# Identity products ahead of the steps of layer 0 for which the plan has TensorE rest

## What was changed

`plan0` also returns `rest`: for every step T, S, K, O or R of TensorE that the plan begins more than 2 us after the end of TensorE's step before it, that many microseconds. Before such a step TensorE waits for its bank, and then multiplies the 128x128 identity by itself (bf16) into the bank's first 128 columns, once for each 0.07 us of the rest less 0.6 us. The step then goes on as before (its wait for its bank is already met), and its own products overwrite the bank. All other steps and engines are as they were.

```diff
@@ plan0
     assert len(done) == len(node)
+    begin = [done[("PE", e)] - node[("PE", e)][0] for e in out["PE"]]
+    rest = {e: t - done[("PE", f)] for f, e, t in zip(out["PE"], out["PE"][1:], begin[1:]) if e[0] in "TSKOR"}
+    out["rest"] = {e: t for e, t in rest.items() if t > 2.0}
     return out
@@ tensor_program
                     gate_row(c, hf, P[hf]).then_inc(*p_bc.up((1, c, hf)))
+
+            def keep_clock(e, us):
+
+                bank_free(e)
+                for _ in range(int((us - 0.6) / 0.07)):
+                    eng.matmul(bank0(e)[:, 0:128], lhsT=identb[:, :], rhs=identb[:, :], start=True, stop=True)
 
@@ tensor_program
             for e in plan["PE"]:
+                if e in plan["rest"]:
+                    keep_clock(e, plan["rest"][e])
                 if e[0] in kinds:
                     unit0(e)
                 else:
```

## The program it belongs to

```python
for l in range(DEPTH):
    h = rms_norm(x, norm_w[l]) * (1.0 + sc) + sh
    out = even_mixer(h, ...) if l % 2 == 0 else odd_mixer(h, ...)
    x = x + g * out
y = rms_norm(x, final_norm_w)

def even_mixer(h, ...):
    p = h @ w_in                                   # queries, gates, values
    # per direction, chunkwise: scan of log gates, q * exp(b), k * exp(-b)
    # o = mask(q k^T) v + q S_prev,   S = g S + k^T v
    o = group_rms_norm(o, gn_w) * silu(g)
    return o @ w_out
```

## Where the time went without the edit

| | us |
|---|---|
| median of 3 runs | 814.41 (813.53 to 827.71) |
| the profiled execution, its own time | 813.43 |
| span of its slowest core | 811.0 |
| spans of the eight cores | 805.2 to 811.1 |
| mean granted clock of TensorE, by core | 0.901 to 0.908 |
| TensorE busy with matmuls | 691.0 (85%) |
| ScalarE, VectorE, GpSimd busy | 508.5, 480.4, 267.3 |

### Profiler output for the unedited kernel

The page is one execution under the profiler, slowest core; times in us unless marked ns, Lnnn a source line. Parts: engine busy times, 40 slices in busy tenths (PEclk is TensorE's granted clock), DMA queues, the critical chain, the costliest instruction groups (busy, mean ns, idle before and its releaser), DMA issues.

```text
span 811.0 us, 14577 instructions; the slowest of 8 cores (805.2 to 811.1 us)
## 1 busy us (share of the span) xinstructions
PE 691.0 (85%) x4536; PEld 396.6 (49%) x4536; DVE 480.4 (59%) x801; ACT 508.5 (63%) x881; POOL 267.3 (33%) x307
## 2 busy tenths in 40 slices
PE   1038997499988879999999988999999999987894
PEld 0036653356554655464444445566466466443342
DVE  2315477677788767632556885275565566564397
ACT  3647998776888775354433554376676676665385
POOL 8000134454345532231152201214334424312174
PEclk9999996888999886769757998999999999996898
DMA  9999481913844304213349877754277447217134
GB/s 164 275 162 121 61 86 34 99 25 49 106 77 61 64 13 74 41 28 52 62 92 241 250 179 98 92 82 40 55 103 75 78 71 79 58 41 231 41 131 181
DMA packets 109722, 78.51 MB, mean 97 GB/s; under 512 B 50216, under 2 KB 102084, under 8 KB 109648
## 3 DMA queue, kind: packets, MB, share of 16 engines
q0 software_dynamic: 74048, 33.87, 38.2%
q1 hardware_dynamic: 35600, 43.72, 17.0%
HBM read 89.42 MB, written 22.02 MB: 137 GB/s over the span
## 4 chain that ended last, share of the span: by engine, by line
PE 65%; DVE 11%; DMA 8%; ACT 7%; issue 7%; POOL 1%; DVEq 0%; ACTq 0%; POOLq 0%; SPq 0%
PE P L786 15%; DMA mem<-ada_w 6%; PE P L959 5%; PE S L786 4%; PE O L786 4%; PE Y L786 2%; PE P L924 2%; PE S L802 2%; PE X L786 2%; PE O L1050 1%; PE O L802 1%; PE Y L1016 1%; DVE mem L1666 1%; DVE mem L1661 1%; DMA y<-mem 1%
## 5 line engine op out<-in xcount | busy, mean ns | idle before, releaser
L786 PE MATMUL P<-hT,mem 128*128 128x512 bf16 x728 | 173.4, 387 | 9.7 <-ACT mem L1299 7.2
L786 PEld LDWEIGHTS P<-hT,mem 128*128 128x128 bf16 x728 | 71.0, 100 | 92.8 <-issue 20.7
L1949 POOL TENSOR_TENSOR mem<-mem 128x512 bf16<-128x512 f32 x24 | 27.7, 1155 | 146.4 <-ACT mem L1338 146.4
L1146 ACT ACTIVATE mem<-mem 128x1024 bf16<-128x1024 f32 x30 | 31.7, 1056 | 36.1 <-DVE mem L1651 25.9
L1917 POOL TENSOR_TENSOR ogT<-ogT,mem 128x512 bf16<-128x512 bf16 x24 | 30.8, 1285 | 64.6 <-ACT mem L1261 63.8
L1558 DVE TENSOR_TENSOR_SCAN mem<-consts_sb,mem 128x516 f32<-128x516 f32 x36 | 48.6, 1350 | 3.7
L1859 POOL TENSOR_TENSOR xe<-mem,zero 128x8 f32<-128x8 f32 x36 | 15.0, 420 | 101.5 <-DVE mem L1558 101.3
L1692 DVE TENSOR_TENSOR mem<-P,mem 128x512 bf16<-128x512 f32 x32 | 21.9, 683 | 41.5 <-PE P L786 41.5
L959 PE MATMUL P<-mem,hT 128*128 128x256 bf16 x384 | 45.3, 273 | 0.2 <-DVE mem L1695 0.2
L1714 DVE TENSOR_TENSOR mem<-S,mem 128x512 bf16<-128x512 f32 x48 | 32.7, 684 | 18.4 <-PE S L1028 18.4
L786 PE MATMUL S<-hT,mem 128*128 128x512 bf16 x152 | 40.7, 420 | 0.0
(11 more groups left out here) (378 smaller groups left out, 1722.6 us busy)
## 6 DMA issues: line engine op xcount, KB each, us to landing
mem<-ada_w POOLq DMA_DIRECT2D x12, 1024.0 KB, 15.4
mem<-x SPq DMA_DIRECT2D x24, 512.0 KB, 11.8
y<-mem SPq DMA_DIRECT2D x15, 512.0 KB, 3.8
mem<-w_in_odd POOLq DMA_DIRECT2D x24, 256.0 KB, 8.1
mem<-w_in_even POOLq DMA_DIRECT2D x21, 256.0 KB, 10.8
st_r<-mem SPq DMA_DIRECT2D x16, 256.0 KB, 4.3
mem<-w_in_even POOLq DMA_DIRECT2D x6, 512.0 KB, 12.0
hT<-y SPq DMA_DIRECT2D x6, 512.0 KB, 8.6
```

Source lines behind the costliest of these rows:

```text
L786: mm = eng.matmul(bank[:, :], lhsT=W[:, kc, c0:c0 + 128], rhs=hT[:, kc, tok0:tok0 + 512], start=kc == 0, stop=kc == 7)
L1146: eng.activation(out=junk, in_=src, func=AF.Square, accum_out=stat[:, b:b + 1]).then_inc(*line_.up(key + ("sq",)))
L1949: eng.tensor_tensor(out=rs1, in0=r1, in1=sg1[:, p * 512:(p + 1) * 512], op=ALU.mult).then_inc(*g_w.up((h, p)))
```

## A guess before measuring

TensorE, ScalarE and VectorE were taken to set layer 0's pace in turns. Products costing 20 us, less 9 us of clock given back, left TensorE 11 us later; about half absorbed, +4 us at the end: 818 us, range 806 to 832.

## On the chip

Slower: a run takes 1.4% more time than it did.

| | before | after |
|---|---|---|
| ratio of the time | 1 | 1.0137, interval 1.0106 to 1.0168 |
| the profiled execution, its own time, us | 813.43 | 822.80 |
| span of the slowest core, us | 811.1 | 820.3 |
| spans of the eight cores, us | 805.2 to 811.1 | 815.2 to 820.3 |
| mean granted clock of TensorE, by core | 0.901 to 0.908 | 0.919 to 0.925 |

The ratio compares repeated executions, leaving out those in which the cores of one die ran longer at a lower granted clock; so it isn't the quotient of the two profiled ones. The kernel became slower by 1.37%: 11.2 us on the 814.41 us of before, with 8.6 to 13.7 us as interval. It became slower although TensorE's mean clock rose. The change added 378 products.

A forecast was written before the change was run, and what follows sets the result against it.

The forecast's parts named there:

- Reading the rests as waits for a bank: Layer 0: TensorE's four longest rests, 20.0 us together, wait for readers that free the step's PSUM bank, not for operands.
- Cost of the products: At the four longest rests of layer 0: about 250 products, 14 us at full clock, estimated at 20 us.
- Clock given back: Work behind the filled rests runs at full clock: 1.7 us for each of some five projection units, 9 us.
- that half of the delay would vanish in later bank waits: After the fills: about half of TensorE's 11 us delay goes into later bank waits and shorter-planned rests, leaving +4 us.
- The second ground: Part of TensorE's delay goes into rests that the plan has shorter than the chip; no size of its own.
- The way to the other side: Planned rests mostly wait for operands; products fill them and 9 us of half clock return free: 806 us; over 2% faster 0.03.

## Afterwards

### Why the prediction was wrong: the loss foreseen, its absorption not

**The main cause of the loss.** The products wait for the PSUM bank of the step that they precede, and it is this bank that comes free last and ends TensorE's rest: in the plan at all seven places, in the trace at six (at the seventh it shows no rest at all). So they begin when the rest is over, and delay the step. The longest fill, 158 products ahead of the statistics step R of head group 0, began 11.0 us after TensorE had stopped and took 11.6 us more. With this fill alone the kernel took 1.0076 of before, with the six others alone 1.0029, with all 1.0137. Put into another bank that was already free, the same 158 products ran inside the rest at full clock and the kernel took 0.9973; all seven so placed gave 0.9896. So it wasn't the number of products, since all 378 run there too. The long fill is the larger part of the loss; the six short ones together cost no more than 0.7% (1.0029, with 0.9993 to 1.0066 as interval). The two parts add up to 1.05% of the 1.37%; the rest lies within the noise.

**Reading the rests as waits for a bank: right.** The prediction took this from the releasers. The wait of 10.4 us ended with ScalarE's Ln of an earlier statistics step, which is no operand of R, but the reader of its bank. The trace after shows the same rests, about as long (11.0 us the longest), ahead of the first product. What the prediction didn't see is that R's operand was missing too for the first 6.6 us of the 10.4; the bank alone held it for 3.5 us. The Trainium skill, "Perfetto Trace Analysis", section "Optimization Strategy", says that a gap that repeats on the engine that should be saturated can mean that SBUF or PSUM has no room for the next tile. This trace agrees that such a gap can be a wait for PSUM (11.0 us for one bank), but not that room was short: the same 158 products, sent to the bank two places further, began at once. The shortage is one of order.

**Cost of the products: 20 us forecast, 29.3 us measured.** The forecast took the four longest rests of the trace and about 250 products; the plan had seven, with 378 (29.3 us on the slowest core), of which 275 stood at those four. The pace was as forecast, 0.08 us for each product: it was their number that was too small.

**Clock given back: 9 us forecast, about 16 us measured.** On one and the same core TensorE stood 1.5 us ahead of the kernel before as layer 0 began, and 11.7 us behind it at the last output projections of layer 0: 13.2 us lost, where 30.8 us of products were added on that core. Its busy time over the same steps, before and after (window, its length, busy PE, PEld, DVE, ACT and POOL, granted clock):

```profile
72.00:450.00 378.00, 348.12 (x2280) 197.35 (x2279) 240.18 (x406) 254.37 (x406) 138.34 (x202) 0.85 0.50 74
```

```profile
70.50:461.70 391.20, 362.38 (x2658) 221.56 (x2657) 240.99 (x406) 255.11 (x406) 141.45 (x202) 0.87 0.47 70
```

TensorE was busy for 14.3 us more, not 30.8: its other steps took 16.5 us less, with the mean granted clock at 0.87 instead of 0.85. It stood still for 28.8 us against 29.9, 1.1 us less, and 30.8 - 16.5 - 1.1 is the 13.2 us lost. The fill ahead of T of group 3 paid for itself this way (1.67 us of products, 1.73 us off the projection unit behind it). After the last fill TensorE's delay on that core shrank too, from 14.0 us ahead of it to 11.7 us at the end of layer 0, in spite of its 4.6 us of products: it comes behind small products, without a rest, at a place where the kernel before works at half clock. The timeline of the kernel before there, and of the one after (on its slowest core):

```profile
414.48 3.57 PE L924 MATMUL P<-mem,ogT 128*128 128x512 bf16 x8 [0.65 <-issue]
```

```profile
425.65 4.57 PE L920 MATMUL X<-identb 128*128 128x128 bf16 x53
...
431.35 1.89 PE L933 MATMUL P<-mem,ogT 128*128 128x512 bf16 x8 [0.24 <-issue]
```

Both terms were too small, and their difference, 11 us forecast against 13.2 us, came out nearly right by luck, because one miss made up for the other. The Trainium skill, "TensorE: Matmul & The Clock Gate", section "A second HAM failure mode: psum-queue depth-cycling", describes a kernel whose clock swings between its two levels because TensorE idles briefly as it cycles through PSUM banks. This trace shows the half clock behind waits for a bank too (granted 0.50 right behind the rest of 10.4 us), but behind a few long rests and not behind many short ones.

**The step that failed: that half of the delay would vanish in later bank waits.** The forecast went from 11 us late in layer 0 to +4 us at the end, on two grounds: later bank waits would get shorter as ScalarE and VectorE caught up, and part of the delay would go into rests that the plan has shorter than the chip. Measured is +11.2 us (8.6 to 13.7). All of TensorE's idle time in layer 0 became only 1.1 us shorter on the core above, where the forecast needed 7 us (11 less 4). ScalarE and VectorE could not catch up: they had no work. Between 168 and 172 us of the trace after VectorE, ScalarE and GpSimd were busy for 0.00 us, and ScalarE waited 11.4 us for the statistics product behind the fill. So ScalarE was shifted together with TensorE, and the rests behind the fill stayed: 4.2 us against 4.3 at K of group 4. For VectorE and GpSimd, that they lacked work from TensorE is inferred from their 0.00 us. The second ground failed as well: products that begin when a rest is over, as the prediction itself had said, can't use its length, and the four longest rests are longer in the plan (11.7, 4.5, 2.9 and 2.7 us) than on the chip (10.4, 4.3, 2.7 and 2.6 us).

**What did come off.** On that core the delay fell by about 4 us at the border of the layers, to 7.6 us. It isn't taken from waits there (TensorE's sum to 7.3 us after and 7.8 us before, 470 to 535 us); the clock differs: before, TensorE begins layer 1 in a window of granted 0.51, after, at 1.00, and its first projections there took 6.54 us before and 3.61 us after. At the end the core was 8.9 us behind (820.0 against 811.1 us). Whether it would do so in every execution isn't shown by these runs. With the products ahead of R alone, TensorE lost 9.2 us at the rest and the kernel 6.2 us.

**The way to the other side: right, and not taken by this change.** The prediction had said that products which lie inside the rests return the half clock free of charge, 806 us. Its condition was that the rests are waits for operands. They stayed waits for banks; products sent to another bank, a free one, ran inside them all the same, and the kernel took 0.9896, 8.5 us below before. That this is next to the 8.4 us of the prediction is in part luck, since the clock given back was mis-sized. It was no way for the change as written.

### What to carry to other kernels

Before a rest is filled, read what ends it: a filler that needs the resource that the rest waits for runs after the rest, at its full length, and here first at the low clock. Give filler products a PSUM bank that is free when the rest begins; here that turned +1.4% into -1.0% with the same products. And a delay of the engine that feeds the others isn't absorbed by their idle time if they idle because of it: look whether they have work during the added stretch.

### What the runs showed of the hardware

TensorE's clock also fell with no idle time in the records. In the kernel before, it was busy throughout, from 315.6 to 318.9 us with products of 64 rows and 64 columns alone, and then the granted clock went from 0.99 to 0.50; windows of 3 us:

```profile
316.00:319.00 3.00, 3.00 (x23) 2.12 (x23) 2.12 (x5) 1.09 (x3) 1.17 (x2) 0.99 0.00 0
319.00:322.00 3.00, 3.00 (x18) 1.67 (x17) 3.00 (x5) 1.03 (x2) 1.18 (x1) 0.50 0.27 76
322.00:325.00 3.00, 3.00 (x24) 1.94 (x23) 2.19 (x6) 2.85 (x4) 0.00 (x0) 0.50 0.06 14
```

Why it fell there, no run shows.

Back-to-back identity products ahead of R brought it from 0.50 to 1.00 (windows from 164 to 176 us of the kernel after), and held it at 1.00 through the rest when they went into a free bank and began right behind the last step before the rest.

With all seven fills in free banks, the run of 158 products was cut behind the 123rd by "issue" on three cores, for 2.0, 2.0 and 0.9 us; on the five others it wasn't. What TensorE lacked there the records don't name, and no run was made for it.
